# Last 256 columns of the output projection: two token tiles in separate PSUM banks, each normalised and stored by itself

### What is the reference?

```python
def rms_norm(x, g):
    xf = x * lax.rsqrt(jnp.mean(x * x, axis=-1, keepdims=True) + 1e-6)
    return xf * g
...
merged = sigmoid(bg_pool) * y_pool + sigmoid(bg_gla) * y_gla     # 2048 x 1024
out = merged @ w_out                                             # 1024 x 1024 weights
x = x + gate * rms_norm(out, g_post)                             # f32, 2048 x 1024
```

### What does the change do?

In the last block, tile 1 goes to a bank of its own (bank 4), and a semaphore tells ScalarE when tile 0 is complete. From there each tile has its own chain: square, Ln, Exp, mean, Newton step, product. The sums of the first three blocks, scaled and with epsilon added, become the bias of Ln (`fin_part`); one Ln on data of no meaning is put behind the second block; the Newton step is three operations long. The product with `gate_row` in the last block is done by tile. The products of tile 0 and tile 1 are written in halves of 512 columns; tile 0 is stored in one transfer, tile 1 in two.

```diff
 # SyncE
-            for tl in range(UN):
-                sp.wait_ge(fin_ready, tl + 1)
-                sp.dma_start(out_d[tl], fin[:, tl, :]).then_inc(out_stored, 16)
-            sp.wait_ge(out_stored, 16 * UN)
+            sp.wait_ge(fin_ready, 2)
+            sp.dma_start(out_d[0], fin[:, 0, :]).then_inc(out_stored, 16)
+            for half in range(2):
+                cols = slice(512 * half, 512 * half + 512)
+                sp.wait_ge(fin_ready, 3 + half)
+                sp.dma_start(out_d[1, :, cols], fin[:, 1, cols]).then_inc(out_stored, 16)
+            sp.wait_ge(out_stored, 48)
 # TensorE
                 for tl in range(UN):
+                    if j == 3 and tl == 1:
+                        bank = ps[:, FIN_BANK]
...
+                    if j == 3 and tl == 0:
+                        last.then_inc(half_done, 1)
                 last.then_inc(item_done, 1)
 # ScalarE
-                act.wait_ge(item_done, n + 1)
+                if j < 3:
+                    act.wait_ge(item_done, n + 1)
                 for tl in range(UN):
                     if j:
                         act.wait_ge(fin_ss_ready, UN * (j - 1) + tl + 1)
-                    act.activation(fin_sq[:, tl, :], ps[:, n % RING, CHUNK * tl:CHUNK * tl + CHUNK], ACT.Square,
+                    bank = n % RING
+                    if j == 3 and tl == 0:
+                        act.wait_ge(half_done, halves_counted(len(CHUNKS) - 1) + 1)
+                    if j == 3 and tl == 1:
+                        act.wait_ge(item_done, n + 1)
+                        bank = FIN_BANK
+                    act.activation(fin_sq[:, tl, :], ps[:, bank, CHUNK * tl:CHUNK * tl + CHUNK], ACT.Square,
                                    accum_out=fin_ss[:, tl, j:j + 1]).then_inc(fin_ss_ready, 1)
-            act.wait_ge(fin_sum, 1)
-            rough_rms(act, fin_rs[:, :], fin_mean[:, :], D, fin_logged, fin_rough, 1)
+                    if j == 3:
+                        rs = fin_rs[:, tl:tl + 1]
+                        act.wait_ge(fin_ss_ready, UN * j + tl + 1)
+                        act.wait_ge(fin_sum, 2)
+                        act.activation(rs, fin_ss[:, tl, 3:4], ACT.Ln, scale=1.0 / D, bias=fin_part[:, tl:tl + 1]).then_inc(fin_logged, 1)
+                        act.wait_ge(fin_logged, tl + 2)
+                        act.activation(rs, rs, ACT.Exp, scale=-0.5).then_inc(fin_rough, 1)
+                if j == 1:
+                    act.activation(fin_rs[:, :], fin_ss[:, :, 0], ACT.Ln, bias=one_col[:, :]).then_inc(fin_logged, 1)
+                    act.wait_ge(fin_logged, 1)
 # VectorE
-            for j in range(4):
+            for j in range(3):
...
-                if j == 3:
-                    dve.tensor_reduce(fin_mean[:, :], fin_ss[:, :, :], mybir.AxisListType.X, ALU.add).then_inc(fin_sum, 1)
...
-            dve.wait_ge(fin_rough, 1)
-            better_rms(dve, fin_rs[:, :], fin_mean[:, :], fin_mean[:, :], D, fin_step, fin_rstd, 1)
-            dve.wait_ge(fin_rstd, 1)
-            dve.wait_ge(fin_gated, 4)
-            dve.wait_ge(x_own_loaded, 16)
-            for tl in range(UN):
-                dve.scalar_tensor_tensor(fin[:, tl, :], fin[:, tl, :], fin_rs[:, tl:tl + 1], x_own[:, tl, :],
-                                         ALU.mult, ALU.add).then_inc(fin_ready, 1)
+            dve.tensor_reduce(fin_part[:, :], fin_ss[:, :, 0:3], mybir.AxisListType.X, ALU.add).then_inc(fin_sum, 1)
+            dve.wait_ge(fin_sum, 1)
+            dve.tensor_scalar(fin_part[:, :], fin_part[:, :], 1.0 / D, EPS, ALU.mult, ALU.add).then_inc(fin_sum, 1)
+            dve.wait_ge(fin_sum, 2)
+            dve.wait_ge(x_own_loaded, 16)
+
+            def mean_and_gated(tl):
+                at = slice(CHUNK * 3, CHUNK * 4)
+                dve.wait_ge(fin_ss_ready, UN * 3 + tl + 1)
+                dve.scalar_tensor_tensor(fin_mean[:, tl:tl + 1], fin_ss[:, tl, 3:4], 1.0 / D, fin_part[:, tl:tl + 1],
+                                         ALU.mult, ALU.add).then_inc(fin_step, 1)
+                bank = FIN_BANK if tl else ITEM_AT["wo", 3] % RING
+                dve.tensor_tensor(fin[:, tl, at], ps[:, bank, CHUNK * tl:CHUNK * tl + CHUNK], gate_row[:, at],
+                                  ALU.mult).then_inc(fin_gated, 1)
+
+            def step(tl, out, a, scalar, b, op, count):
+                dve.scalar_tensor_tensor(out[:, tl:tl + 1], a[:, tl:tl + 1], scalar, b[:, tl:tl + 1], op, ALU.mult).then_inc(fin_rstd, 1)
+                dve.wait_ge(fin_rstd, count)
+
+            def newton_step(tl):
+                dve.wait_ge(fin_rough, tl + 1)
+                dve.wait_ge(fin_step, tl + 1)
+                step(tl, fin_new, fin_rs, 1.0, fin_rs, ALU.mult, 3 * tl + 1)
+                step(tl, fin_new, fin_new, -0.5, fin_mean, ALU.mult, 3 * tl + 2)
+                step(tl, fin_new, fin_new, 1.5, fin_rs, ALU.add, 3 * tl + 3)
+
+            def finished(tl, half):
+                at = slice(512 * half, 512 * half + 512)
+                dve.scalar_tensor_tensor(fin[:, tl, at], fin[:, tl, at], fin_new[:, tl:tl + 1], x_own[:, tl, at],
+                                         ALU.mult, ALU.add).then_inc(fin_ready, 1)
+
+            mean_and_gated(0)
+            newton_step(0)
+            dve.wait_ge(fin_gated, 4)
+            finished(0, 0)
+            finished(0, 1)
+            mean_and_gated(1)
+            newton_step(1)
+            dve.wait_ge(fin_gated, 5)
+            for half in range(2):
+                finished(1, half)
```

More of the change, by code:

```diff
@@ L160, in build_program @@
     fin_ss = buf("fin_ss", [P, UN, 4], START, OUT)
+    fin_part = buf("fin_part", [P, UN], START, OUT)
     fin_mean = buf("fin_mean", [P, UN], START, OUT)
     fin_rs = buf("fin_rs", [P, UN], START, OUT)
+    fin_new = buf("fin_new", [P, UN], START, OUT)
     newton = buf("newton", [P, UN], START, OUT)
@@ L297, in build_program @@
     K_BANK, Z_BANK, S_BANK, M_BANK, R_BANK = (0, 1), 2, 3, (4, 5, 6), 7
+    FIN_BANK = 4
     KD_BANK = M_BANK[1:]
```

### What did one profiled run look like?

One profiled execution on the slowest core, in us unless ns is written; L12 is line 12 of the kernel. 1 busy time (PEld: TensorE's weight loads), 2 busy tenths in 40 slices (PEclk: granted clock), 3 DMA queues, 4 the chain that ended last, 5 costly groups with the idle time before them and its releaser, 6 DMA issues.

```text
span 608.2 us, 10398 instructions; the slowest of 8 cores (603.6 to 608.2 us)
## 1 busy us (share of the span) xinstructions
PE 539.1 (89%) x3364; PEld 476.5 (78%) x3364; DVE 423.7 (70%) x581; ACT 320.5 (53%) x485; POOL 224.0 (37%) x159
## 2 busy tenths in 40 slices
PE   2689879999999999787878989998999997999993
PEld 0346667878887787666778989998999997999993
DVE  0556667988888888668897784665555688757753
ACT  1325655767767775634674462345666553434331
POOL 1006011636464645544830560593000436715000
PEclk9787898999999999987987989999999998999997
DMA  7995132425262533411345212544333674796401
GB/s 224 331 353 184 70 138 105 138 106 157 88 216 71 197 95 120 151 61 26 131 140 173 71 64 86 198 141 138 130 102 117 217 269 139 259 315 224 173 1 69
DMA packets 19684, 91.02 MB, mean 150 GB/s; under 512 B 3232, under 2 KB 3232, under 8 KB 12848
## 3 DMA queue, kind: packets, MB, share of 16 engines
q1 hardware_dynamic: 18768, 85.12, 40.8%
q0 software_dynamic: 576, 4.19, 2.1%
q10 hardware_dynamic: 288, 1.05, 0.8%
HBM read 89.30 MB, written 1.05 MB: 149 GB/s over the span
## 4 chain that ended last, share of the span: by engine, by line
PE 63%; DVE 12%; issue 8%; DMA 8%; ACT 6%; SPq 1%; DVEq 1%; ACTq 0%; POOL 0%; POOLq 0%
PE ps L735 12%; PE ps L737 12%; PE ps L736 12%; DMA ada_w<-ada 4%; PE ps L663 3%; PE ps L664 3%; PE ps L665 3%; DMA gk_bias<-gkb 2%; PE ps L614 2%; PE ps L615 2%; PE ps L616 2%; DVE w_lo L1402 2%; PE ps L583 1%; PE ps L604 1%; ACT w_hi L1009 1%
## 5 line engine op out<-in xcount | busy, mean ns | idle before, releaser
L1402 DVE TENSOR_TENSOR w_lo<-stage,w_hi 128x1024 fp32r<-128x1024 f32 x82 | 127.1, 1576 | 55.4 <-ACT w_hi L1009 55.1
L1009 ACT ACTIVATE w_hi<-stage 128x1024 fp32r<-128x1024 f32 x82 | 85.2, 1056 | 101.0 <-PE ps L737 93.7
L735 PE MATMUL ps<-h_own_hi,w_hi 128*128 128x256 f32 (+1 forms) x384 | 112.0, 292 | 11.2 <-DVE w_lo L1402 10.7
L1813 POOL TENSOR_TENSOR m_sum<-m_sum,m_part 128x512 f32<-128x512 f32 x56 | 74.3, 1341 | 98.2 <-ACT m_part L1017 98.2
L736 PE MATMUL ps<-h_own_lo,w_hi 128*128 128x256 f32 (+1 forms) x384 | 110.4, 287 | 0.0
L737 PE MATMUL ps<-h_own_hi,w_lo 128*128 128x256 f32 (+1 forms) x384 | 110.3, 287 | 0.0
L735 PEld LDWEIGHTS ps<-h_own_hi,w_hi 128*128 128x128 f32 x384 | 74.7, 195 | 12.3 <-issue 12.2
L737 PEld LDWEIGHTS ps<-h_own_hi,w_lo 128*128 128x128 f32 x384 | 74.6, 194 | 0.0
L736 PEld LDWEIGHTS ps<-h_own_lo,w_hi 128*128 128x128 f32 x384 | 74.5, 194 | 0.1
L663 PE MATMUL ps<-kw_hi,xn_hi 128*128 128x512 f32 x112 | 47.7, 426 | 9.7 <-DVE kw_lo L1327 4.1
L1017 ACT ACTIVATE m_part<-ps,scale_bwd 128x512 f32<-128x512 f32 x56 | 38.0, 682 | 33.1 <-DVE m_sum L1413 28.5
(11 more groups left out here) (259 smaller groups left out, 1400.1 us busy)
## 6 DMA issues: line engine op xcount, KB each, us to landing
stage<-chunks SPq DMA_DIRECT2D x41, 1024.0 KB, 5.0
xs<-xr SPq DMA_DIRECT2D x17, 512.0 KB, 5.7
ada_w<-ada SPq DMA_DIRECT2D x8, 1024.0 KB, 13.9
xt<-xt SPq DMA_DIRECT2D x16, 512.0 KB, 6.7
xr_s<-xr SPq DMA_DIRECT2D x13, 512.0 KB, 4.8
gate_w<-ada POOLq DMA_DIRECT2D x4, 1024.0 KB, 7.9
gk_in<-gk SPq DMA_DIRECT2D x9, 256.0 KB, 6.8
wk_in<-wk SPq DMA_DIRECT2D x4, 512.0 KB, 21.3
```

The source lines that it names most:

```text
L735: pe.matmul(bank, lhs[0], rhs[0], start=first, stop=False)
L1009: act.activation(w_hi[n % 2][:, :, cols], stage[n % STAGES][:, :, cols], ACT.Copy).then_inc(chunk_hi, 1)
L1402: dve.tensor_tensor(w_lo[n % 2][:, :, cols], stage[n % STAGES][:, :, cols], w_hi[n % 2][:, :, cols].bitcast(F32), ALU.subtract).then_inc(c ...
L1813: pool.tensor_tensor(m_sum[1][:, c, :], m_sum[1][:, c, :], m_part[n % 2][:, :], ALU.add).then_inc(m_bwd_added, 1)
```

### How long did it take before?

| what | value |
|---|---|
| median of 3 runs | 611.29 us |
| the profiled execution, own time | 609.79 us |
| its span on the slowest core (core 3) | 608.2 us |
| spans of the 8 cores | 603.6 to 608.2 us |
| granted TensorE clock, mean by core | 0.946 to 0.957 |
| PE busy | 539.1 us, 89% |
| DVE busy | 423.7 us, 70% |
| ACT busy | 320.5 us, 53% |

### Faster or slower?

The edit saved 0.62% of the run time.

| | before | changed |
|---|---|---|
| median of 8 runs | 611.33 us | 607.03 us (606.28 to 607.79) |
| ratio, 95% interval | | 0.9938 (0.9921 to 0.9955) |
| profiled execution, own time | 609.79 us | 606.78 us |
| its span on the slowest core | 608.2 us (core 3) | 605.2 us (core 4) |
| last matmul to end of last product, all 8 cores | 7.08 to 7.09 us | 3.75 to 3.76 us |

The account below looks back on a forecast made before the run. TensorE was taken to bound the kernel to its last matmul, 598.03 of 608.2 us, leaving a serial tail of about 10.2 us. Gains of 3.3 + 0.2, about 3.5 us, gave 607.7 us, range 606.2 to 609.2.

Parts of the forecast that it names:

- The path of tile 1: Behind the last matmul: one square, Ln, Exp, three Newton operations, two half products; 3.6 to 3.8 us against 7.1.
- Tile 0 hidden: Tile 0, complete 2.9 us before tile 1, ends its half products near 598.9, so nearly all its chain is hidden.
- The table load: ScalarE's table load of 1.28 us leaves the tail and moves behind the second block, where ScalarE is idle.
- The way to no gain: Early Ln brings a table without Exp, each tile loads twice at 1.28 us per load: 611.5 us; chance 4%.
- the list of removed pieces: Out of the tail: table load 1.28 us, one 1.2 us product; square, reduction, mean and copy, together about 1 us.
- The store: End of the tail: last store half as large, predecessor under way, fixed part stays; gain 0.2 us.

### Why the prediction came true, and the term that was mis-sized

**The main cause.** The kernel is 3.8 us faster (ratio 0.9938, interval 0.9921 to 0.9955) because the serial tail behind the last matmul fell from 10.25 to 6.34 us, and the largest part of that is the head start of the first token tile: it is squared 2.88 us before the second one, so its inverse root is made under the second tile's matmuls, and its products run half under the last of these and half under the second tile's square and Ln. With that head start alone taken away, all else of the change kept, the stretch from last matmul to last product was 6.35 us, beside 3.75 changed and 7.09 before: 2.6 us of the gain gone by one wait. The other large part is the table load of 1.28 us, which leaves this stretch with or without the head start. The two overlap (2.6 and 1.28 are more than the 3.33 us won): with only the table moved the stretch was 5.81 us, and the rest of the change took it to 3.75.

**The path of tile 1.** Forecast: one square, Ln, Exp, three Newton operations and two half products, 3.6 to 3.8 us, with single steps that add up to 3.8. Measured: 3.75 to 3.76 us on all eight cores. This held, in part since small errors cancelled: the square came sooner and was shorter than forecast (0.08 and 0.48 us beside 0.14 and 0.6), and the two half products were longer (1.41 beside 1.3).

**Tile 0 hidden.** Forecast: its products end 0.87 us behind the last matmul (598.9 beside 598.03). Measured: 599.79 beside 598.92, also 0.87. The number held. The forecast had these products end while TensorE still worked on tile 1 and ScalarE squared it; by its own figures TensorE is done by then, and in the trace the square was over too (599.47). They are hidden all the same, as tile 1's Newton step can't start before its Exp. The reserve was small: when the changed kernel loaded its table in tile 0's chain, tile 0's products came 1.28 us later, ScalarE was still in time for tile 1 and VectorE was not, and 1.0 us was lost. That leaves a reserve of 0.27 us.

**The table load.** Forecast: 1.28 us leaves the path and lands in ScalarE's idle time, and squares behind the early Ln bring no second table. With nothing but the early Ln added to the old kernel, the same stretch went from 7.09 to 5.81 us, 1.28 less, and no second load came. The way to no gain that the forecast named, two loads per tile and 611.5 us, did not occur. The Trainium skill, "ScalarE: Activation LUTs", section on table sets, has Ln and Exp in one set, and the trace agrees (one load of 1.28 us, Exp 0.1 us behind Ln). The same page, section "What ACT_TABLE_LOAD costs", has 1.28 us for the load and 1.38 us of drain beside it; here taking the load out saved 1.28 us and no more, and the measurement decides.

**What the list of removed pieces hid.** The forecast also named the pieces that leave the path: the table, one product of 1.2 us, and about 1 us of small operations. They make 3.5 us, not the 3.3 us that the path itself gave; the product is worth less than it says, since two half products of 1.41 us stand where 2.48 us stood, 1.07 us less. And only the table leaves the path by itself. The product and one square leave it because tile 0 is early. Without the head start, the same early table and the same short chain saved 0.74 us of 7.09 instead of 3.33: after the table's 1.28 us, the work by separate tiles cost 0.54 us more than the old work on both tiles together (6.35 beside 5.81). Here splitting pays by the overlap alone.

**The store.** This is the term that was off: a gain of 0.2 us was forecast from a last store half as large with its predecessor under way, "since its fixed part stays", and 0.58 us was measured (3.16 to 2.58 us, means of eight cores). With the last tile stored in one transfer again it took 3.03 us, so 0.45 us comes from storing it in two halves, and the other 0.13 us from the greater distance to tile 0's store. The fixed part did stay: from issue to first packet it is 0.82 us with two halves and with one store. What the forecast left out is the earlier start. Either way all 512 KB of the tile are still to go when the last product is ready; with two halves the first is issued one half product earlier, and the packets run from 0.23 to 1.78 us behind the last product instead of 0.89 to 2.36. Of these 0.66 us 0.58 is left at the last packet and 0.45 at the end, where single executions differ by some 0.1 us. The Trainium skill, "DMA: Bandwidth & Descriptors", section on the anatomy of one DMA on the GpSimd path, puts a fixed part of about 2.0 us beside a part that goes with the bytes. These stores are issued by SyncE and not by GpSimd; their landing times, 2.6 us for 512 KB and 2.2 us for 256 KB, agree in kind: half the bytes, five sixths of the time.

**The sum.** 3.33 us to the last product and 0.58 us behind it make 3.9 us, where 3.5 was forecast; the medians differ by 4.3 and the ratio makes 3.8. The time of 607.03 us lies 0.7 us under the forecast 607.7, 0.4 of which is the store. The rest can't be told from the spread of the runs. Whether the body of the kernel moved can't be told either: in the mean of eight cores the last matmul of the profiled execution came at 595.8 us before and at 596.8 us afterwards, but between the eight runs of the changed kernel alone the mean span less the tail of 6.3 us goes from 595.6 to 597.6 us.

### What carries over to other kernels?

A kernel that ends in a reduction over its last block has a serial tail that no busy share shows; add it up piece by piece from the chain of waits behind the last matmul. The gain is in letting the first part of the last block finish early enough to run its chain beside the second part's work, and the check is whether each engine is free before the second part needs it, the last one in the chain above all. Split the last store too: its first part can be issued while the last part is still computed, so the stream of bytes starts earlier, here by 0.66 us, of which about 0.5 us was left at the end.

### What did the runs show of the hardware?

- The stretch from last matmul to last product is the same on all 8 cores within 0.03 us in each of the kernels, whatever their spans (599 to 609 us) did. Differences of 0.1 us can be read there that no timing of the whole kernel resolves.
- VectorE's operations overlap slightly when nothing makes them wait: tile 1's mean starts at 604.10 while the pair of products before it, 602.77 with 1.42 us, runs to 604.19; the Newton step starts 0.34 us after the start of a gate product of 0.42 us. With the first tile held back, such overlaps added up to 0.26 us.
- The square of 0.38 us and the gate product of 0.42 us that read tile 0's bank while TensorE wrote another left the matmuls at their pace of 0.12 us in the changed kernel.
- The last tile's store, issued by SyncE, moved its first bytes 0.79 to 0.85 us after its issue started, with one transfer of 512 KB as with two of 256 KB, on all 8 cores; the end of the span came 0.66 to 0.79 us behind its last packet, in the means of the executions.
